# A one-core decoder trunk: five filler products in the router, and the loads of the experts' rows held back to the last six weight chunks

## The chip, the cores and the metric

The kernel runs on one core of a Trainium2 chip. The metric is the device time of the whole program in microseconds (us), lower is better. The engines are TensorE (PE in the profile, PEld for its weight loads), VectorE (DVE), ScalarE (ACT), GpSimd (POOL) and SyncE (SP). Each runs its own list of instructions in order. They meet by semaphores: an instruction can wait until a counter has reached a value, and raises counters when it is done.

## The reference

Two layers over 256 tokens of width 1024. Each layer has a mixer (three token mixers, merged by gates) and then a channel mixer, which is a dense SwiGLU in layer 0 and eight experts in layer 1:

```
def moe_ffn(h, router_w, w1, w3, w2):
    logits = (h @ router_w).astype(jnp.float32)
    vals, idx = lax.top_k(logits, TOP_K_EXPERTS)        # 2 of 8
    probs = jax.nn.softmax(vals, axis=-1)
    gate = jnp.sum(one_hot(idx, N_EXPERTS) * probs[..., None], axis=-2)
    out = jnp.zeros_like(h)
    for e in range(N_EXPERTS):
        out = out + gate[..., e:e + 1] * swiglu(h, w1[e], w3[e], w2[e])
    return out
```

Everything is float32. An expert's three weights are 1024x3584, 1024x3584 and 3584x1024; all eight are 352 MB, and each number of them is read once.

## The kernel before

The program is written out engine by engine. Its parts follow each other in time: mixer of layer 0, dense part, mixer of layer 1, router (about 701 to 711 us), experts (about 711 us to the end).

**Router.** TensorE makes the logits of the 256 tokens (two blocks of 128), line 1293. VectorE picks two experts per token from them (`sel_r`, line 2536, semaphore `picked`). TensorE then counts, with four small products (lines 1312 to 1317), each token's rank at its expert. VectorE turns the rank into a slot and into a 0/1 matrix `pick` for expert 0 (line 2569), and TensorE gathers expert 0's tokens with it (line 1406). Around the rank products, `stay_awake(times)` (line 1300) issues products of 512 columns into a part of PSUM that nobody reads: eight before and four after.

**Experts.** Each expert has 96 slots for tokens. The weights come in chunks of 1 MB, 42 per expert and 336 in all, into a ring of six places (`raw`, `RAW = 6`). SyncE's load of chunk n waits until `used`, the count of chunks that TensorE is done with, has reached n - 5 (line 595). TensorE's products on them are lines 1333 and 1336. The unit of the loop is a stripe of 512 hidden columns: two chunks of w1, two of w3, then two of w2 for the stripe before. In a stripe TensorE first multiplies by w1, then turns the `hid` of the stripe before (line 1364), then multiplies by w3, then by w2, which reads the turned `hidT`. VectorE copies the turned tile from PSUM to `hidT` (line 2591) after the turn. TensorE's products by w2 wait for that copy:

```
def down(n, i, turns, first=False, middle=None):
    pe.wait_ge(S["hidT_copied"], i - DENSE_STRIPES)
```

**Rows of the experts.** Experts 0 to 6 store their 96 rows to a tensor `y_rows` in HBM (GpSimd's queue, line 2835). When the seven are stored, GpSimd issues four indirect DMAs (line 2916), each of which fetches 128 rows of 4 KB, one per token, into `y_back`: first and second choice of two blocks. They raise `y_loaded` by 16 each. VectorE adds them to `x_tok` with four instructions, `add_rows(k, b)` (line 2636). The first of them waits for all four loads, and it stands in VectorE's list ahead of the last stripe of the last expert:

```
if last and rnd == 0:
    add_rows(0, 0)
stripe(i, t, turns + t - 1)
if last:
    hidden(value(dve, i + t + 1 - DENSE_STRIPES), last_hidT)
    if rnd == 0:
        add_rows(0, 1)
        add_rows(1, 0)
```

`stripe` starts with the copy to `hidT` of the stripe before. The last expert's own rows don't go through HBM: they are scattered with a product (lines 1444, 1446), added to `x_tok` (line 2626) and stored (line 666).

Of the kernel before, what the change touches and what calls it, by code (L numbers as in the profile page):

```python
# [37 lines left out]
EXPERTS = 8  # L38
# [13 lines left out]
RAW = 6  # L52
# [7 lines left out]
MOE_CHUNKS = 6 * MOE_STRIPES  # L60
MIX0 = [0, MIX_CHUNKS + DENSE_CHUNKS]
DENSE0 = MIX_CHUNKS
MOE0 = 2 * MIX_CHUNKS + DENSE_CHUNKS
# [62 lines left out]
def trunk(nc, x, gains, w_in, par, w_glu, w_out_a, w_out_b, w_out_c, w_o, rope, slot_ids, ffn_w1, ffn_w3, ffn_w2,  # L126
          router_w, moe_w1, moe_w3, moe_w2, table_store, out):
    with ExitStack() as ctx:
# [3 lines left out]
        def sem(name):  # L132
            return ctx.enter_context(nc.semaphore(name))
# [110 lines left out]
        hi_done, lo_done, used = sem("hi_done"), sem("lo_done"), sem("used")  # L244
# [427 lines left out]
        def _(pe):  # L672
# [149 lines left out]
            def turn_x(b, halves):  # L822

                for half in halves:
                    pe.wait_ge(S["x_added"], 8 + 2 * b + half + 1)
                    for k in range(4 * half, 4 * half + 4):
                        tr = pe.transpose(ps[:, 4 + 2 * b + half, (k % 4) * P:(k % 4 + 1) * P],
                                          x_tok[:, b, k * P:k * P + P], ident[:, :])
                    tr.then_inc(S["hT_ps"], 1)
# [454 lines left out]
            def route():  # L1284

                def logits_of(b):

                    dst = ps[:, 0, b * EXPERTS:(b + 1) * EXPERTS]
                    for k in range(KD):
                        tok = slice(k * P, k * P + P)  # L1290
                        if k % 4 == 0:
                            pe.wait_ge(S["hT_hi_done"], 12 + 2 * b + k // 4 + 1)
                        mm = pe.matmul(dst, y_back[:, b, 0, tok], router_sb[:, k, :], start=b == 0 and k == 0,
                                       stop=k == KD - 1, skip_group_check=True)
                    return mm

                def stay_awake(times):

                    for _ in range(times):
                        pe.matmul(ps[:, 3, :], hT_hi[:, 0, 0:P], hT_hi[:, 0:2, :].rearrange("p k t -> p (k t)"),  # L1300
                                  start=True, stop=True, skip_group_check=True)

                pe.wait_ge(S["router_scaled"], 1)
                logits_of(0)
                pe.wait_ge(S["upper_made"], 1)
                pe.matmul(ps[:, 2, 24:25], upper[:, :], ones[:, 0:1], start=True, stop=True, skip_group_check=True)
                turn_x(1, (1,))
                logits_of(1).then_inc(S["logits_ps"], 1)
                stay_awake(8)
                pe.wait_ge(S["triangle_done"], 2)  # L1310
                pe.wait_ge(S["picked"], 1)
                pe.matmul(ps[:, 2, 0:16], upper_r[:, :], sel_r[:, :, :].rearrange("p b e -> p (b e)"), start=False,
                          stop=False, skip_group_check=True)
                pe.matmul(ps[:, 2, 8:16], ones_r[:, :], sel_r[:, 0, :], start=False, stop=True, skip_group_check=True)
                pe.matmul(ps[:, 2, 16:24], ones_r[:, :], sel_r[:, 0, :], start=False, stop=False,
                          skip_group_check=True)
                pe.matmul(ps[:, 2, 16:24], ones_r[:, :], sel_r[:, 1, :], start=False, stop=True,
                          skip_group_check=True).then_inc(S["rank_ps"], 1)
                stay_awake(4)
# [206 lines left out]
            dense()  # L1526
            mixer(1)
            route()
            experts(0)
            pe.wait_ge(S["most_done"], 1)  # L1530
# [511 lines left out]
        def _(dve):  # L2042
# [137 lines left out]
            def best(layer, b, first, last):  # L2180

                keys = (b + 1) * P
                sc = keybias[:, b, 0:keys]
                work, _, _ = choice_rows(b)
                if b == 1 and first == 0:

                    dve.wait_ge(S["qkT_ps"], 2 * (layer + 1))
                for r in range(first, last):
                    src = sc if r == 0 else work
                    own.then(dve.max(top8[:, :], src))  # L2190
                    if r < TOPK // 8 - 1:
                        own.then(dve.match_replace(work, top8[:, :], src, DEAD))
# [299 lines left out]
            def route():  # L2492
# [18 lines left out]
                dve.wait_ge(S["inv_done"], BLOCKS)  # L2511
                dve.wait_ge(S["logits_ps"], 1)
                lg, shifted_l, ex, gt, eq, rank, keep, _, tmp = (rt[:, k] for k in range(9))
                for b in range(BLOCKS):
                    own.step(dve.tensor_scalar(lg[:, b, :], ps[:, 0, b * EXPERTS:(b + 1) * EXPERTS],
# [185 lines left out]
        def _(pool):  # L2701
# [130 lines left out]
            def store_y(e):  # L2832

                pool.wait_ge(S["y_taken"], 1 + 4 * (e + 1))
                pool.dma_start(y_rows[e * SLOTS:(e + 1) * SLOTS, :], y_sb[:, :]).then_inc(S["rows_stored"], 16)  # L2835
# [75 lines left out]
                    .then_inc(S["xg_loaded"], 16)  # L2911
            store_y(EXPERTS - 2)
            pool.wait_ge(S["rows_stored"], 16 * EXPERTS)
            for k in range(2):
                for b in range(BLOCKS):
                    pool.indirect_dma_start(y_back[:, b, k, :], None, y_rows,
                                            bass.IndirectOffsetOnAxis(row_of_choice[:, k, b:b + 1], 0))\
                        .then_inc(S["y_loaded"], 16)
# [65 lines left out]
```

## Time and profile before

| | us |
|---|---|
| median of 3 runs | 1647.67 |
| lowest, highest | 1647.63, 1649.05 |
| the profiled execution's own time | 1651.2 |
| its span, first to last instruction | 1649.4 |
| mean granted TensorE clock | 0.990 of full |

Busy time over the span, from the page:

```profile
PE 1614.8 (98%) x20940; PEld 1498.3 (91%) x20940; DVE 582.3 (35%) x784; ACT 397.8 (24%) x527; POOL 404.5 (25%) x541
```

"Idle before" in a row is time in which the engine did nothing before the instruction, and the arrow names what ended it. PEclk is the granted clock, where 1.00 is 2.4 GHz and 0.50 is 1.2 GHz. The DMA share is that of the 16 DMA engines.

### The profile page before, as it was taken

Reading aid. Unit: us, or ns where it says so; the run is one execution under the profiler, and the core shown is the slowest. Engines: PE = TensorE matmul, PEld = TensorE weight load, DVE = VectorE, ACT = ScalarE, POOL = GpSimd, SP = SyncE. Lnnn points to the kernel's source line nnn. Section 1 sums busy time; section 2 is a strip of 40 time slices with the busy share of each in tenths; the row PEclk is TensorE's granted clock in tenths of the full one; section 3 lists DMA queues with packets and bytes.
Section 4 is the critical chain, followed back from the end, with each engine's and each line's share of the span. In section 5 each row is a group of like instructions: output and inputs, shape, how many; then the busy total and the mean of one; then the engine's idle time right before and its main releaser. Section 6 shows DMA issues by size and latency. Waiting matters only on the chain.

```text
span 1649.4 us, 46626 instructions
## 1 busy us (share of the span) xinstructions
PE 1614.8 (98%) x20940; PEld 1498.3 (91%) x20940; DVE 582.3 (35%) x784; ACT 397.8 (24%) x527; POOL 404.5 (25%) x541
## 2 busy tenths in 40 slices
PE   8999999999999999999999999999999999999998
PEld 5887888999978788899999999999999999999997
DVE  4799866466568977510000000000000000000002
ACT  4245455544454554510000000000000000000000
POOL 8856900999434523120000000000000000000100
PEclk9899999999999999999999999999999999999999
DMA  8453456556544455389999999999999999999996
GB/s 298 130 177 128 145 176 229 186 195 206 179 154 129 147 173 178 120 293 374 392 387 387 390 391 387 387 387 393 389 387 395 385 389 392 389 386 391 395 394 255
DMA packets 212094, 481.10 MB, mean 292 GB/s; under 512 B 7936, under 2 KB 32640, under 8 KB 211696
## 3 DMA queue, kind: packets, MB, share of 16 engines
q1 hardware_dynamic: 207456, 463.34, 77.4%
q0 software_dynamic: 4064, 14.95, 2.7%
q8 instruction: 122, 2.00, 0.5%
q10 hardware_dynamic: 432, 0.65, 0.1%
q14 instruction: 20, 0.16, 0.0%
HBM read 472.49 MB, written 6.42 MB: 290 GB/s over the span
## 4 chain that ended last, share of the span: by engine, by line
PE 67%; DVE 2%; DMA 1%; ACT 0%; issue 0%; DVEq 0%
PE ps L1336 33%; PE ps L1333 20%; PE ps L676 2%; PE ps L677 2%; PE ps L678 2%; PE ps L1364 2%; DMA raw<-moe_w 1%; PE ps L722 1%; PE ps L723 1%; PE ps L724 1%; DVE w_lo L306 1%; PE ps L912 0%; PE ps L1425 0%; PE ps L1300 0%; PE ps L1406 0%; DVE keybias L2169 0%
## 5 line engine op out<-in xcount | busy, mean ns | idle before, releaser
L1336 PE MATMUL ps<-raw,xgT 128*32 128x128 f32 x5424 | 611.6, 273 | 0.0
L1333 PE MATMUL ps<-raw,xgT 128*32 128x384 f32 x5424 | 604.2, 487 | 1.6 <-DMA raw<-moe_w 1.6
L1336 PEld LDWEIGHTS ps<-raw,xgT 128*32 128x32 f32 x5424 | 587.5, 110 | 0.0
L1336 PE MATMUL ps<-raw,hidT 128*32 128x128 f32 x2640 | 297.5, 273 | 0.0
L1333 PE MATMUL ps<-raw,hidT 128*32 128x384 f32 x2640 | 293.9, 486 | 0.0
L1336 PEld LDWEIGHTS ps<-raw,hidT 128*32 128x32 f32 x2640 | 287.5, 110 | 0.0
L306 DVE TENSOR_TENSOR w_lo<-raw,w_hi 128x2048 fp32r<-128x2048 f32 (+1 forms) x97 | 238.3, 2465 | 114.2 <-ACT w_hi L300 113.6
L2591 DVE COPY hidT<-ps 128x384 f32<-128x384 f32 x55 | 30.7, 558 | 564.1 <-PE ps L1364 564.1
L300 ACT ACTIVATE w_hi<-raw 128x2048 fp32r<-128x2048 f32 (+1 forms) x97 | 185.2, 1910 | 174.9 <-PE ps L678 83.4
L1333 PEld LDWEIGHTS ps<-raw,xgT 128*32 128x32 f32 x5424 | 215.9, 109 | 10.1 <-issue 9.8
L1886 ACT ACTIVATE sil<-ps 128x384 f32<-128x384 f32 (+1 forms) x67 | 33.9, 506 | 736.9 <-PE ps L1336 736.9
L2835 POOL DMA_DIRECT2D y_rows<-y_sb x7 | 3.8, 545 | 618.3 <-ACT y_sb L1976 618.3
L2444 DVE TENSOR_TENSOR hid<-sil,ps 128x384 f32<-128x384 f32 (+1 forms) x67 | 38.5, 574 | 279.6 <-PE ps L1336 277.3
L676 PE MATMUL ps<-w_hi,hT_hi 128*128 128x512 f32 (+1 forms) x264 | 105.7, 401 | 3.9 <-DVE uv L2155 3.2
L1333 PEld LDWEIGHTS ps<-raw,hidT 128*32 128x32 f32 x2640 | 106.8, 109 | 1.0 <-issue 0.2
L677 PE MATMUL ps<-w_lo,hT_hi 128*128 128x512 f32 (+1 forms) x264 | 103.8, 393 | 0.0
L678 PE MATMUL ps<-w_hi,hT_lo 128*128 128x512 f32 (+1 forms) x264 | 103.7, 393 | 0.0
L1224 PE MATMUL ps<-hT_hi,w_hi 128*128 128x256 f32 x336 | 95.2, 283 | 0.0
L1226 PE MATMUL ps<-hT_hi,w_lo 128*128 128x256 f32 x336 | 95.1, 283 | 0.0
L1228 PE MATMUL ps<-hT_lo,w_hi 128*128 128x256 f32 x336 | 95.1, 283 | 0.0
L722 PE MATMUL ps<-hT_hi,w_hi 128*128 128x256 f32 x224 | 64.9, 290 | 2.4 <-DVE w_lo L306 2.4
L676 PEld LDWEIGHTS ps<-w_hi,hT_hi 128*128 128x128 f32 x264 | 50.2, 190 | 16.1 <-DVE uv L2155 3.6
(417 smaller groups left out, 2253.1 us busy)
## 6 DMA issues: line engine op xcount, KB each, us to landing
raw<-moe_w SPq DMA_DIRECT2D x336, 1024.0 KB, 9.8
raw<-w_in SPq DMA_DIRECT2D x44, 1024.0 KB, 5.6
raw<-ffn_w SPq DMA_DIRECT2D x33, 1024.0 KB, 5.3
raw<-w_o SPq DMA_DIRECT2D x8, 1024.0 KB, 4.9
raw<-w_out_a SPq DMA_DIRECT2D x4, 1024.0 KB, 4.8
raw<-w_out_c SPq DMA_DIRECT2D x4, 1024.0 KB, 5.0
raw<-w_out_b SPq DMA_DIRECT2D x4, 1024.0 KB, 4.9
raw<-w_in SPq DMA_DIRECT2D x4, 904.0 KB, 4.8
```

The source lines that it names most:

```text
L300: act.activation(w_hi[:, n % SPLIT, 0:width], raw[:, n % RAW, 0:width], ACT.Copy)\
L306: dve.tensor_tensor(w_lo[:, n % SPLIT, 0:width], raw[:, n % RAW, 0:width], w_hi[:, n % SPLIT, 0:width].bitcast(F32), ALU.subtract)\
L676: pe.matmul(dst, x_hi, hi, start=first, stop=False, skip_group_check=True)
L677: pe.matmul(dst, x_hi, lo, start=False, stop=False, skip_group_check=True)
L678: return pe.matmul(dst, x_lo, hi, start=False, stop=last, skip_group_check=True)
L722: pe.matmul(dst, wh, x_hi[:, k0 + k, :], start=start, stop=False, skip_group_check=True)
L1224: pe.matmul(dst, hi[:, k, cols], hT_hi[:, k, :], start=k == 0 and c == 0, stop=False, skip_group_check=True)
L1226: pe.matmul(dst, lo[:, k, cols], hT_hi[:, k, :], start=False, stop=False, skip_group_check=True)
L1228: mm = pe.matmul(dst, hi[:, k, cols], hT_lo[:, k, :], start=False, stop=k == KD - 1, skip_group_check=True)
L1333: pe.matmul(ps[tile_rows(g), bank, 0:WIDE], x_of(g), w[:, 0:WIDE], start=first, stop=last, skip_group_check=True, tile_position=(0, TILE * g))
L1336: mm = pe.matmul(ps[SLOTS:P, bank, g * P:(g + 1) * P], x_of(g), w[:, WIDE:HALF], start=first and g == 0, stop=last, skip_group_check=True, ...
L2444: dve.tensor_tensor(hid[:, 0:width], sil[:, 0:width], ps[:, 1, 0:width], ALU.mult)\
```

## The change

Two edits. The router issues five products in place of eight between the logits and the rank products. And GpSimd, before the four loads into `y_back`, waits in addition until `used` has reached the end of the experts' chunks less six (`MOE0 + EXPERTS * MOE_CHUNKS - RAW`, that is 330 of the 336 chunks of the experts).

```
@@ -1306,7 +1306,7 @@
                 logits_of(1).then_inc(S["logits_ps"], 1)
-                stay_awake(8)
+                stay_awake(5)
                 pe.wait_ge(S["triangle_done"], 2)
                 pe.wait_ge(S["picked"], 1)
@@ -2911,6 +2911,7 @@
             store_y(EXPERTS - 2)
             pool.wait_ge(S["rows_stored"], 16 * EXPERTS)
+            pool.wait_ge(used, MOE0 + EXPERTS * MOE_CHUNKS - RAW)
             for k in range(2):
                 for b in range(BLOCKS):
                     pool.indirect_dma_start(y_back[:, b, k, :], None, y_rows,
```

On TensorE, in the router, between the logits and the ranks (`x8` is the number of equal instructions in a row):

```order
 L1293 MATMUL ps<-router_sb,y_back 128x8 [waits hT_hi_done]
 L1293 MATMUL ps<-router_sb,y_back 128x8 x3
-L1300 MATMUL ps<-hT_hi 128x512 x8
+L1300 MATMUL ps<-hT_hi 128x512 x5
 L1312 MATMUL ps<-sel_r,upper_r 128x16 [waits picked,triangle_done]
 L1314 MATMUL ps<-sel_r,ones_r 128x8
```

Three products are gone; nothing else changes its place on TensorE.

On GpSimd, the end of its list (lines 2916 and 2917 are the same statement before and after; `xg_tok` are the tokens of the next expert):

```order
 L2909 DMA xg_tok<-table_store,token_of 96x1024 [waits gather_ps,token_done]
 L2835 DMA y_rows<-y_sb 96x1024 [waits y_taken]
-L2916 DMA y_back<-y_rows,row_of_choice 128x1024 [waits rows_stored]
-L2916 DMA y_back<-y_rows,row_of_choice 128x1024 x3
+L2917 DMA y_back<-y_rows,row_of_choice 128x1024 [waits used,rows_stored]
+L2917 DMA y_back<-y_rows,row_of_choice 128x1024 x3
```

No instruction moves on GpSimd; the first of the four loads waits for one semaphore more, and nothing stands behind them.

VectorE's list is the same in both. This is the part of it in the last stripe of the last expert:

```order
L2636 SCALAR_TENSOR_TENSOR x_tok<-y_back,gate_of_choice,x_tok 128x1024 [waits y_loaded]
L2591 COPY hidT<-ps 128x384 [waits hidT_ps]
L2444 TENSOR_TENSOR hid<-sil,ps 128x384 [waits hidT_ps,used,sil_done]
L2591 COPY xgT<-ps 128x384 [waits hidT_ps]
L2636 SCALAR_TENSOR_TENSOR x_tok<-y_back,gate_of_choice,x_tok 128x1024
L2636 SCALAR_TENSOR_TENSOR x_tok<-y_back,gate_of_choice,x_tok 128x1024 [waits acc_done]
```

The addition that waits for the loads stands directly ahead of the copy to `hidT`.

## Rows read from the trace of the kernel before

**Rows 1.** waits of TensorE from 700 us on (us in total, times, longest)

```profile
PE ps L1333 <- DMA raw<-moe_w: 1.6, 1, 1.6
PE ps L1444 <- DVE y_lo L2609: 1.0, 1, 1.0
```

**Rows 2.** stretches (us; busy us of PE, PEld, DVE, ACT, POOL; PEclk, DMA share, GB/s)

```profile
1480.00:1500.00 20.00, 20.00 (x366) 19.63 (x358) 1.11 (x2) 0.49 (x1) 0.00 (x0) 1.00 1.04 392
...
1555.00:1560.00 5.00, 3.44 (x60) 3.04 (x53) 0.56 (x1) 0.49 (x1) 0.00 (x0) 1.00 1.04 404
...
1625.00:1632.00 7.00, 7.00 (x127) 6.63 (x123) 1.83 (x3) 0.00 (x0) 0.00 (x0) 1.00 0.91 363
```

**Rows 3.** in order of time, TensorE around 1557 us (start us, us, engine line op)

```profile
1558.11 0.52 PE L1333 MATMUL ps<-raw,xgT 128*32 128x384 f32 x3 [1.56 <-DMA raw<-moe_w]
```

**Rows 4.** in order of time, GpSimd's queue: first and last of the four loads

```profile
1543.57 1.00 POOL L2916 DMA_INDIRECT y_back<-y_rows,row_of_choice  x1 [6.58 <-DMA y_rows<-y_sb]
...
1547.38 0.94 POOL L2916 DMA_INDIRECT y_back<-y_rows,row_of_choice  x1 [0.30 <-issue]
```

**Rows 5.** the loads into y_back, all four, with their time to landing

```profile
L2916 POOL DMA_INDIRECT y_back<-y_rows,row_of_choice x4: 937/946/1003, 1543.6 to 1547.4; - x4
...
DMA to landing us min/median/max: 7.6/9.3/10.4
```

**Rows 6.** the last weight chunk's issue by SyncE

```profile
L595 SPq DMA_DIRECT2D raw<-moe_w x1: 378/378/378, 1623.1 to 1623.1; - x1
```

**Rows 7.** in order of time, VectorE in the last expert

```profile
1613.08 1.28 DVE L2636 SCALAR_TENSOR_TENSOR x_tok<-y_back,gate_of_choice,x_tok 128x1024 f32<-128x1024 f32 x1
1623.56 0.56 DVE L2591 COPY hidT<-ps 128x384 f32<-128x384 f32 x1 [9.21 <-PE ps L1364]
```

**Rows 8.** in order of time, TensorE in the last expert

```profile
1628.64 0.50 PE L1333 MATMUL ps<-raw,hidT 128*32 128x384 f32 x3
...
1630.14 0.55 PE L1364 MATMUL ps<-ident,hid 128*128 128x128 f32 x3
```

**Rows 9.** the four stores of the result, time to landing

```profile
DMA to landing us min/median/max: 2.9/4.2/4.3
```

**Rows 10.** in order of time, TensorE after a wait in layer 0

```profile
125.69 0.79 PE L676 MATMUL ps<-w_hi,hT_hi 128*128 128x512 f32 x1 [3.16 <-DVE uv L2155]
...
128.84 0.40 PE L677 MATMUL ps<-w_lo,hT_hi 128*128 128x512 f32 x1
```

**Rows 11.** stretches after TensorE's waits that ended at 125.7 and 43.3 us

```profile
125.50:128.50 3.00, 2.81 (x7) 2.24 (x8) 2.86 (x8) 2.81 (x3) 2.68 (x4) 0.50 0.94 270
...
43.00:44.00 1.00, 0.72 (x4) 0.73 (x5) 0.97 (x2) 0.00 (x0) 1.00 (x3) 0.75 1.02 389
44.00:53.00 9.00, 9.00 (x28) 6.52 (x27) 2.72 (x8) 2.43 (x4) 5.35 (x18) 0.50 0.08 30
53.00:54.00 1.00, 1.00 (x4) 0.86 (x3) 1.00 (x2) 0.00 (x0) 1.00 (x1) 0.63 0.03 8
```

**Rows 12.** in order of time, the router

```profile
705.63 3.66 PE L1300 MATMUL ps<-hT_hi 128*128 128x512 f32 x8
...
707.76 0.17 DVE L2536 TENSOR_TENSOR sel_r<-rt 128x16 fp32r<-128x16 f32 x1
...
708.72 0.33 PEld L1312 LDWEIGHTS ps<-sel_r,upper_r 128*128 128x128 f32 x1
...
709.38 0.25 PE L1317 MATMUL ps<-sel_r,ones_r 128*128 128x8 f32 x1
...
709.74 0.18 DVE L2541 TENSOR_TENSOR rt<-ps,sel_r 128x16 f32<-128x16 f32 x1 [1.66 <-PE ps L1317]
...
710.67 0.63 PEld L1406 LDWEIGHTS ps<-pick,h_all 128*128 128x128 f32 x5 [0.44 <-DVE pick L2569]
```

**Rows 13.** stretches of the router

```profile
706.00:707.00 1.00, 1.00 (x3) 0.74 (x3) 0.90 (x8) 0.73 (x1) 0.00 (x0) 0.50 1.00 381
...
709.00:710.00 1.00, 1.00 (x7) 0.88 (x7) 0.22 (x2) 0.00 (x0) 0.00 (x0) 0.95 1.02 408
```

More of the change, by code:

```diff
@@ L1308, in route @@
                 logits_of(1).then_inc(S["logits_ps"], 1)
-                stay_awake(8)
+                stay_awake(5)
                 pe.wait_ge(S["triangle_done"], 2)
@@ L2913, in _ @@
             pool.wait_ge(S["rows_stored"], 16 * EXPERTS)
+            pool.wait_ge(used, MOE0 + EXPERTS * MOE_CHUNKS - RAW)
             for k in range(2):
```

## The prediction

> **What bounds the kernel now.** I read TensorE's waits first. From 700 us on, where the router and the experts stand, TensorE waits twice: 1.6 us for a weight chunk and 1.0 us at the end [rows 1]. The stretches agree: in 1480 to 1500 us TensorE is busy for all 20 us while the DMA engines show a share of 1.04 at 392 GB/s [rows 2]. The experts are bound by TensorE, with a transfer system that has little to spare. So anything that keeps TensorE from working in the experts is paid in full, and a transfer costs nothing as long as nobody waits for it.
>
> The in-order rows show the one gap: at 1558.11 us, 1.56 us of idle time ended by a weight chunk [rows 3]. In the stretch 1555 to 1560 us TensorE is busy for 3.44 of 5 us, and the DMA engines are full [rows 2]. Some 10 us earlier GpSimd had issued its four loads into `y_back`, at 1543.57 to 1547.38 us [rows 4], which landed 7.6 to 10.4 us after their issue [rows 5]. They are 2.1 MB (4 x 128 rows x 4 KB), or 5.3 us at 392 GB/s, and pushed the weight chunks back.
>
> **Edit 2, the wait on GpSimd.** It removes a wait and adds one.
>
> *Removed.* Without 2.1 MB of rows between the weight chunks, the wait of 1.56 us has no cause: it is the only one for a chunk in 336 chunks. I take -1.56 us (between -1.56 and 0, if the chunk had been late anyway).
>
> *When the loads start now.* The awaited count, the end less six, is what SyncE waits for before it loads the very last chunk: chunk 335 needs `used` at 330. That issue is at 1623.1 us [rows 6]. So GpSimd's first load starts there, and the fourth 3.81 us later (1547.38 - 1543.57 [rows 4]), at 1626.9 us. I keep the clock of the old trace here; both ends shift together.
>
> *When they land.* The weight chunks' queue is still full then: the DMA engines' share is 0.91 in 1625 to 1632 us [rows 2], so the rows meet traffic as they did before. The earlier landings were 7.6 to 10.4 us after issue [rows 5]. Middle: 9.0 us, so the fourth lands at 1635.9 us (1634.5 to 1637.3). The nearest row on a quiet system is the result's stores, 2.9 to 4.3 us, half as large [rows 9]: 1629.8 us would be the lowest end.
>
> *Who waits for them.* VectorE's first addition waits for all four, and it stands ahead of the copy to `hidT` in the last stripe of the last expert. Before, it ran at 1613.08 us, when its data had been there for over 50 us, and the copy followed at 1623.56 us, as soon as TensorE had turned the tile [rows 7]. Now VectorE sits at the addition until 1635.9 us. Behind it stand the copy, the `hid` product and all that follows. TensorE can do the w3 products (already under way at 1623.5 us), which end at 1628.64 us, where its first product by `hidT` started [rows 8]. That one needs the copy. The copy ends at landing + 0.1 us (handoff, a guess from the 0.03 to 0.1 us between engines elsewhere) + 1.28 us (addition) + 0.56 us (copy) [rows 7] = 1637.8 us; with a handoff of 0.1 us TensorE goes on at 1637.9 us. **Idle: 1637.9 - 1628.6 = 9.3 us** (7.9 to 10.7 with the landings of rows 5; 3.2 from 1629.8 us). Nothing covers it: TensorE has no other work in its list, and what follows (w2 of stripe 5, the turn at 1630.14 us [rows 8], the last w2) is a chain. The other additions and `hid` of the last stripe fit beside TensorE's 1.3 us of w2 products ahead of that turn and the ones behind it, so I count them at nothing.
>
> *The clock after the idle time.* In layer 0 TensorE waited 3.16 us until 125.69 us [rows 10], and the granted clock stood at 0.50 (1.2 GHz) from 125.5 to 128.5 us [rows 11]; the product of 512 columns took 0.79 us at first and 0.40 us at 128.84 us [rows 10]. So work restarted at half clock for some 3.2 us, and half of that, 1.6 us, is lost. The idle time here is three times as long, so I expect the same: **+1.6 us**. Ends: 0 (1.56 us of idle time left the clock at 1.00 [rows 2, 3]) and +5.0 (after a wait that ended at 43.3 us the clock was low until 53.6 us, under sparser work [rows 11]; half of 10 us). What is left of TensorE's work is about 11 us, dense, which speaks for the short one.
>
> **Edit 1, five products for eight.** The eight run at clock 0.50 in 705.6 to 709 us [rows 12, 13], at 0.43 us each (512 columns at 1.2 GHz). `sel_r` is there at 707.93 us (707.76 + 0.17 [rows 12]), but the rank products follow at 709.05 us, when the eight are through: TensorE's filler is late by 1.1 us. Five end at 705.7 + 2.15 = 707.85 us, so the wait is now for `sel_r`. The most that can be won is thus 709.74 - 708.65 = 1.1 us at VectorE's next instruction. But the clock is still low, and it came back only at about 709.05 us: the first rank product's weights take 0.33 us [rows 12] and must wait for `picked`, and the four follow at double the spacing of 0.11 us seen at full clock. That puts the last of them near 708.0 + 0.33 + 3 x 0.22 = 709.0 us instead of 709.38 us, and VectorE's next instruction at 709.3 instead of 709.74 us. The four fillers behind them (1.18 us) stay ahead of the gather, which waits for `pick` by 0.44 us already [rows 12]. I take **-0.45 us**. Ends: -1.1, and +1.7: if the thinner stretch makes the clock stay low for another 3.4 us (as long as it was low here, 705.7 to 709.05 us), half of it is lost in the gather. The gain, if any, goes through to the end, since TensorE bounds what follows and the six places are full.
>
> **Sum.** -1.56 - 0.45 + 9.3 + 1.6 = **+8.9 us**. The profiled execution took 1651.2 us (span 1649.4) and would take 1660.1 (span 1658.3). It stands 3.5 us above the median of the runs; from the median 1647.67 us the forecast is **1656.6 us**, 0.54% slower.
>
> **Rivals.**
>
> *A. The rows land quickly.* The last chunks drain the weight queue in just this time: the share falls from 1.04 to 0.91 in the end [rows 2]. At 4.3 us to landing [rows 9] the fourth is there at 1631.2 us, the copy ends at 1633.1 us, the idle time is 4.6 us and the clock still costs 1.6: +4.2, or 1651.9 us. Against it: the rows are twice as large as those stores and met 7.6 us at least. The Trainium skill ("DMA: Bandwidth & Descriptors", on the anatomy of one DMA by the software path) puts one such transfer at 2.0 us plus its bytes at 436 GB/s; by that 512 KB would take 3.2 us, and the sum would be 1650.8 us. Rows 5, at two to three times that, do not agree while weights stream.
>
> *B. The clock comes back late*, as after 43.3 us: 5.0 us lost instead of 1.6, or landings at their slow end (+1.4): 1658 to 1661.4 us. For it: the longer idle time. Against it: dense work, and the low stretches of 3.2 us after 125.7 us [rows 11] and 3.4 us in the router [rows 12, 13].
>
> *C. Faster than before.* The place is the same copy: if the four loads had landed by 1628.6 - 1.9 = 1626.7 us, TensorE would not wait at all, and only -1.56 - 0.45 = -2.0 us would be left: 1645.7 us. But the fourth is only issued at 1626.9 us. This needs GpSimd's issue and the transfer in 3.6 us from 1623.1 us, against 3.81 us for the issues alone [rows 4]. The point from which it is faster is an idle time under 2.0 us: landing by 1628.7 us.
>
> *D. The router loses*: clock low on, +1.7 in place of -0.45: 1658.8 us.
>
> **How the numbers follow.** Forecast 0.66; A 0.12; B 0.13; D 0.05; C 0.03; 0.01 for no difference. The range reaches from 1652.0 (A with a little of the clock) to 1661.0 us (most of B). 0.2%, about what a measurement of this kernel can tell from no change, is 3.3 us: faster 0.02, same 0.03 (the rest of C and the quick end of A), slower 0.95.
>
> **What would show it.** TensorE's waits after: a new one on `hidT` or its copy of 8 to 11 us at about 1626 us of the new time, and none for a chunk in the 1550s. On VectorE the first addition starts some 12 us after GpSimd's first load, with the copy right behind it. The granted clock is 0.50 at the restart and back after some 3 us. In the router five products, and the gather starts 0.3 to 1.1 us earlier. It would be wrong if the addition did not hold the copy back, if the loads landed in under 5 us, or if the clock stayed up.

## The result

The changed kernel takes 1656.09 us (median of 6 runs, 1653.58 to 1657.91), against 1647.8 us before (6 runs on the same chip). The ratio is 1.0052 with a 95% interval of 1.0041 to 1.0062: slower by 8.3 us. The forecast was 1656.6 us.

TensorE's waits from 700 us on, in the kernel after (us in total, times, longest us). It answers to [rows 1]:

```profile
PE ps L1333 <- DVE hidT L2591: 9.5, 1, 9.5
PE ps L1444 <- DVE y_lo L2609: 1.0, 1, 1.0
PE ps L1312 <- DVE sel_r L2536: 0.2, 1, 0.2
```

The wait for a weight chunk is gone, and one of 9.5 us for the copy to `hidT` (line 2591) has come.

VectorE and GpSimd in the last expert, in order of time (start us, us, engine line op), to be read beside [rows 4, 7]:

```profile
1632.38 1.29 DVE L2636 SCALAR_TENSOR_TENSOR x_tok<-y_back,gate_of_choice,x_tok 128x1024 f32<-128x1024 f32 x1 [23.39 <-DMA y_back<-y_rows,row_of_choice]
1633.58 0.55 DVE L2591 COPY hidT<-ps 128x384 f32<-128x384 f32 x1
```

```profile
1619.65 1.00 POOL L2917 DMA_INDIRECT y_back<-y_rows,row_of_choice  x1 [85.22 <-PE ps L1336]
...
1623.46 0.94 POOL L2917 DMA_INDIRECT y_back<-y_rows,row_of_choice  x1 [0.30 <-issue]
```

VectorE's first addition stood waiting for 23.39 us, until the last of the four loads had landed (1623.46 + 8.9 = 1632.4 us). The copy follows it at once. TensorE's turn of the tile, before and after:

```profile
1622.98 0.55 PE L1364 MATMUL ps<-ident,hid 128*128 128x128 f32 x3
```

```profile
1618.81 0.55 PE L1364 MATMUL ps<-ident,hid 128*128 128x128 f32 x3
```

Before, the copy started 0.6 us after the start of that turn; now it starts 15 us after it. The loads' own times, against [rows 5]:

```profile
L2917 POOL DMA_INDIRECT y_back<-y_rows,row_of_choice x4: 937/946/1002, 1619.7 to 1623.5; - x4
...
DMA to landing us min/median/max: 7.3/7.3/8.9
```

TensorE after the wait, in order of time, and the stretches around it (us; busy us of PE, PEld, DVE, ACT, POOL; PEclk, DMA share, GB/s):

```profile
1634.19 0.86 PE L1333 MATMUL ps<-raw,hidT 128*32 128x384 f32 x3 [9.45 <-DVE hidT L2591]
...
1634.83 0.86 PE L1333 MATMUL ps<-raw,hidT 128*32 128x384 f32 x3
...
1636.91 0.90 PE L1364 MATMUL ps<-ident,hid 128*128 128x128 f32 x3
1637.74 0.52 PE L1333 MATMUL ps<-raw,hidT 128*32 128x384 f32 x3
...
1638.09 0.50 PE L1333 MATMUL ps<-raw,hidT 128*32 128x384 f32 x3
```

```profile
1625.00:1627.00 2.00, 0.00 (x0) 0.00 (x0) 0.00 (x0) 0.00 (x0) 0.00 (x0) 1.00 1.02 418
1628.00:1634.00 6.00, 0.00 (x0) 0.00 (x0) 1.62 (x2) 0.00 (x0) 0.00 (x0) 0.50 0.34 134
1634.00:1637.00 3.00, 2.81 (x25) 2.12 (x26) 0.59 (x2) 0.00 (x0) 0.00 (x0) 0.50 0.00 0
1638.00:1640.00 2.00, 2.00 (x42) 2.00 (x38) 1.97 (x3) 0.00 (x0) 0.00 (x0) 1.00 0.00 0
```

The groups of three products that stood 0.32 us apart stand 0.64 us apart from 1634.19 us on, at clock 0.50; from 1637.74 us on they are back to 0.32. The clock had fallen while TensorE stood idle. From the first product by `hidT` to the first behind the turn it is 3.55 us, against 1.98 us before (1630.62 - 1628.64 us in the old trace), so 1.57 us were lost to the clock.

**Where the time went.** Three instants cut each trace: the first filler of the router (line 1300), the first product on an expert's chunk (line 1333) and the first scatter product (line 1444). Each is the start of that instruction in the order of time.

| stretch, us | before | after | difference |
|---|---|---|---|
| start to first filler | 705.63 | 702.12 | -3.51 |
| router, to the first chunk product | 8.78 | 9.74 | +0.96 |
| experts, to the first scatter product | 925.52 | 935.19 | +9.67 |
| tail, to the end of the span | 9.47 | 9.15 | -0.32 |
| span | 1649.4 | 1656.2 | +6.8 |

The experts' +9.67 us are 9.45 (wait) + 1.57 (clock) - 1.56 (the chunk's wait) = 9.46, with 0.2 us left over: idle time is counted from the end of the product before, and products overlap, so from start to start TensorE was held a little longer than 9.45 us.

The first line has nothing to do with the change. Two stretches of layers 0 and 1, before:

```profile
264.00:273.00 9.00, 6.84 (x41) 6.07 (x40) 6.65 (x10) 7.21 (x11) 0.79 (x2) 0.81 0.42 157
506.00:516.00 10.00, 7.62 (x51) 7.42 (x50) 9.31 (x30) 3.90 (x6) 5.68 (x3) 0.83 0.35 105
```

and after:

```profile
264.00:273.00 9.00, 6.84 (x55) 6.16 (x54) 7.06 (x11) 6.79 (x9) 2.86 (x2) 1.00 0.43 157
506.00:516.00 10.00, 7.60 (x69) 7.35 (x70) 9.48 (x23) 5.36 (x8) 3.77 (x2) 1.00 0.34 105
```

TensorE is busy for the same time in both, but before its clock was at half speed for part of each (0.81 and 0.83 on average) and it got through fewer products (41 against 55, and 51 against 69); after, the clock was not low. These two low stretches lasted 3.4 us each; at half speed that is 1.7 us of work each, 3.4 us of the 3.51. Which low stretches occur, and where, differs between profiles of the same instructions, and so does their cost: with 17.1 us of low clock ahead of the router in both, the first filler started at 702.12 us in the changed kernel and at 698.19 us in the one with five fillers alone (below), whose instructions up to there are the same. The total times of one kernel spread over several us (1639.7 to 1651.4 for the kernel before in 29 runs of one series); the low stretches are a likely part of that, which is not shown run by run. The stretches of the table are therefore the better measure where small effects matter, and totals are for the large ones. One of the 26 runs of the kernel before in another series took 3305 us, twice as long as the others, and stands in none of the ratios.

### The profile page after: what moved, and what is told of

The parts are those of the page before. It is cut to its first block, busy times and chain, and to the rows that moved or that the text cites. A ratio compares the mean times of both kernels' runs of the same rounds, so it can differ in the third digit from the quotient of the medians.

```text
span 1656.2 us, 46621 instructions
## 1 busy us (share of the span) xinstructions
PE 1614.4 (97%) x20937; PEld 1497.0 (90%) x20937; DVE 579.1 (35%) x784; ACT 397.9 (24%) x527; POOL 406.9 (25%) x541
## 4 chain that ended last, share of the span: by engine, by line
PE 67%; DVE 2%; DMA 1%; issue 0%; ACT 0%; POOL 0%; POOLq 0%; DVEq 0%
PE ps L1336 33%; PE ps L1333 20%; PE ps L676 2%; PE ps L678 2%; PE ps L677 2%; PE ps L1364 2%; PE ps L722 1%; PE ps L724 1%; PE ps L723 1%; DVE w_lo L306 1%; DMA y_back<-y_rows,row_of_choice 1%; PE ps L912 0%; PE ps L1425 0%; PE ps L1406 0%; DVE keybias L2169 0%
## 5 line engine op out<-in xcount | busy, mean ns | idle before, releaser
L1224 PEld LDWEIGHTS ps<-hT_hi,w_hi 128*128 128x128 f32 x336 | 64.5, 192 | 0.3
```

Of the source, the lines that this page charges most:

```text
L1224: pe.matmul(dst, hi[:, k, cols], hT_hi[:, k, :], start=k == 0 and c == 0, stop=False, skip_group_check=True)
```

## Experiments

All variants are of the kernel before or of the changed one, as told. "Router", "experts" and "tail" are the stretches of the table above. The kernel before had 925.52 us in the experts, or 923.96 without its wait for a chunk. Two variants leave the loads as they were, and their experts took 925.98 us (five fillers alone, 1.5 us of waits for chunks) and 926.21 us (no filler, 1.8 us); without the waits that is 924.4 us for each. So half a microsecond between two profiles' experts says nothing. Each ratio is against runs of the kernel before in the same series; the medians of those runs were 1647.0, 1645.7 and 1647.9 us in three series, so a variant's median alone tells less than its ratio.

**The loads' wait alone.** Eight fillers, and:

```
+            pool.wait_ge(used, MOE0 + EXPERTS * MOE_CHUNKS - RAW)
```

> Edit 2 alone, with eight fillers in the router. Theory 1 (VectorE's first addition holds the copy to hidT back): TensorE waits 9 to 10 us for the copy, the restart at half clock costs 1.6 us, the wait for a chunk of 1.6 us is gone: +9.4 us, about 1657 us. Theory 2 (the router's clock makes part of the loss: 6.8 us low after against 3.4 before): without edit 1 the low stretch in the router is 3.4 us again, so this kernel is 0.5 to 1.5 us faster than the changed one. If edit 1 gains what I forecast (-0.45 us), this kernel is 0.45 us slower than the changed one.

Measured: median 1657.84 us, ratio 1.0068 (1.0053 to 1.0082). Experts 935.11 us. TensorE's waits:

```profile
PE ps L1333 <- DVE hidT L2591: 9.6, 1, 9.6
PE ps L1444 <- DVE y_lo L2609: 1.0, 1, 1.0
PE ps L1312 <- DVE sel_r L2536: 0.4, 1, 0.4
```

So edit 2 alone makes the whole loss in the experts (935.11 against 935.19 with both). The router took 7.82 us in this profile, with the clock at full speed throughout it, 1.9 us less than the changed kernel's 9.74.

**Five fillers alone.**

```
-                stay_awake(8)
+                stay_awake(5)
```

> Edit 1 alone. As forecast before: -0.45 us, 1647.2 us. By the trace after (clock low for 6.8 us from the first filler on): from the first filler to the first product on a weight chunk 9.8 us instead of 8.8, so +1.0 us, 1648.7 us. If the low stretch is a matter of chance from run to run, this profile shows 3.4 or 6.8 us and the runs spread in steps of 1.7 us.

Measured: 1647.81 us, ratio 1.0004 (0.9990 to 1.0019), no difference that the runs can tell. In this profile too the clock stayed up, and the router took 7.81 us, with five fillers as with eight (7.82). The rows of the kernel with five (first) and with eight (second) show why:

```profile
698.19 1.40 PE L1300 MATMUL ps<-hT_hi 128*128 128x512 f32 x5
700.65 0.25 PE L1312 MATMUL ps<-sel_r,upper_r 128*128 128x16 f32 x1 [1.05 <-DVE sel_r L2536]
...
701.09 1.18 PE L1300 MATMUL ps<-hT_hi 128*128 128x512 f32 x4
```

```profile
698.40 2.08 PE L1300 MATMUL ps<-hT_hi 128*128 128x512 f32 x8
...
701.30 1.18 PE L1300 MATMUL ps<-hT_hi 128*128 128x512 f32 x4
```

At full clock eight fillers take 2.08 us from the first's start, and `picked` comes later than that. Whichever number there is, TensorE waits for VectorE (1.05 us before line 1312 with five, 0.4 us with eight). The second set of fillers starts 2.90 us behind the first in both. At full clock the number does nothing.

**No filler at all ahead of the ranks** (`stay_awake(0)`).

> Edit 1 driven to its end: no filler at all between the logits and the ranks, the loads as before. If fewer fillers lengthen the low clock (6.8 us after against 3.4 before), this one shows 6.8 us or more from the router on, and the router's length is 9.8 us or more against 8.8: +1 to +2.5 us in total. If the low clock is chance, the router takes 7.8 us (nothing low) to 8.8 us, as with five or eight.

Measured: 1645.89 us, ratio 1.0009 (0.9993 to 1.0024). The clock was low for 6.8 us from the end of the last logits (702.7 us) on, and from there to the first chunk product it took 9.5 us, against 8.6 us between the same instants in the kernel before. The low clock is as the first theory has it, but the runs can't tell a loss in the total.

**The router in all profiles.** The twelve kernels with fillers make a small sample, six with each number:

| fillers ahead | router, us, in six profiles | low clock in it |
|---|---|---|
| eight | 7.82, 7.82, 7.82, 8.52, 8.59, 8.78 | 0, 0, 0, 3.4, 3.4, 3.4 us |
| five | 7.81, 7.81, 9.44, 9.74, 9.89, 9.93 | 0, 0, 3.4, 6.8, 6.8, 6.8 us |

In the profile with 9.44 us the clock fell only in the gather, behind the fillers. When the clock fell at the fillers, eight of them had 3.4 us of low clock (3 of 3) and five had 6.8 us (3 of 3). The means are 8.2 and 9.1 us. The falls at the fillers came at about the same place in both groups, 0.1 to 0.9 us behind the first filler with eight and 0.3 to 0.7 us with five, so that place does not explain the difference. In these profiles fewer fillers go with 0.9 us more in the router, through the clock; three falls against three are few, and the totals of five fillers alone don't show it.

**The addition behind the copies.** Eight fillers, GpSimd waits for all but six chunks, and on VectorE:

```
-                    if last and rnd == 0:
-                        add_rows(0, 0)
                     stripe(i, t, turns + t - 1)
                     if last:
                         hidden(value(dve, i + t + 1 - DENSE_STRIPES), last_hidT)
                         if rnd == 0:
+                            add_rows(0, 0)
                             add_rows(0, 1)
```

> Edit 2 alone as in loads_only, but VectorE's first addition stands behind the copies and the product of the last stripe. Theory 1: TensorE's wait of 9.5 us and its low clock go. Landing at 1632.4 us (trace after), then three additions (3.8 us) end at 1636.3, where y_lo was due at about 1634.5: the end is late by 1 to 2 us, and the 1.6 us wait for a chunk is gone: 1646.5 to 1648.5 us. Rival (the late traffic itself costs): the last chunks, now behind 2.1 MB of rows, come late and TensorE waits for them: 1650 us or more.

Measured: 1644.4 us, ratio 0.9991 (0.9980 to 1.0002). Experts 925.14 us: the wait of 9.5 us and the low clock are gone, though the first load is issued 0.84 us behind TensorE's turn as in the changed kernel (1616.13 and 1615.29 us here, 1619.65 and 1618.81 us there) and the loads take as long (7.3 to 8.9 us). This is what shows the cause. TensorE's waits, then VectorE, then TensorE:

```profile
PE ps L1444 <- DVE y_lo L2609: 1.8, 2, 1.2
```

```profile
1615.88 0.56 DVE L2591 COPY hidT<-ps 128x384 f32<-128x384 f32 x1 [10.40 <-PE ps L1364]
...
1628.88 3.80 DVE L2636 SCALAR_TENSOR_TENSOR x_tok<-y_back,gate_of_choice,x_tok 128x1024 f32<-128x1024 f32 x3 [5.28 <-DMA y_back<-y_rows,row_of_choice]
1632.60 0.55 DVE L2606 TENSOR_TENSOR y_lo<-ps,y_hi 96x384 fp32r<-96x384 f32 x1
```

```profile
1633.49 0.47 PE L1444 MATMUL ps<-y_hi,pickT 96*128 96x512 f32 x1 [1.18 <-DVE y_lo L2609]
```

The copy to `hidT` follows the turn at once. The three additions now end at 1632.6 us, and the scatter waits 1.18 us for `y_lo`, which accounts for the 1.2 us above 923.96. No chunk was waited for, so the rival, the late traffic as such, costs TensorE nothing here.

**Clock and idle time apart.** Both edits, and 42 products by the identity in TensorE's list ahead of the first product by `hidT` in the last stripe:

```
 def down(n, i, turns, first=False, middle=None):
+    if middle is not None:
+        for _ in range(42):
+            pe.matmul(ps[:, 7, 0:P], ident[:, :], ident[:, :], start=True, stop=True, skip_group_check=True)
     pe.wait_ge(S["hidT_copied"], i - DENSE_STRIPES)
```

> Both edits, and in TensorE's list 42 products of 128 columns by the identity (9 us of work) just ahead of the first product that reads hidT in the last stripe; they fill the time in which TensorE waits for VectorE's copy. Theory 1: the wait for the copy shrinks from 9.5 us to about 0.5 us, the time lost stays the same, and the clock stays at full speed: from the first product on a weight chunk to the first scatter product 1.6 us less than in the changed kernel (935.2), 933.6 us. Rival: the slow restart is not a matter of idle time: 935.2 us. With five fillers in the router: its length is 7.8 us if the clock doesn't fall there, 8.8 or more if it does.

The fillers (each product stands as two in the profile), and the stretches with and behind them:

```profile
1625.67 9.64 PE L1371 MATMUL ps<-ident 128*128 128x128 f32 x84
```

```profile
1625.00:1635.00 10.00, 10.00 (x97) 9.80 (x89) 1.47 (x2) 0.00 (x0) 0.40 (x1) 1.00 0.61 245
1635.00:1640.00 5.00, 4.97 (x82) 4.42 (x85) 3.33 (x5) 0.00 (x0) 0.00 (x0) 1.00 0.01 3
```

Measured: experts 933.71 us against 935.19, 1.5 us less; the clock stays at 1.00. TensorE had 9.6 us of filler to do, up to 1635.31 us, and its first product by `hidT` started at 1635.34 us; VectorE's copy had ended at 1635.28 us. So the 9.5 us are idle time set from outside, and about 1.5 us on top are the clock. (In the total, 1657.75 us, this can't be seen among the spread of the low stretches elsewhere.)

**When the loads start.** Both edits, with 8 in place of `RAW` (6):

> Both edits, with the wait for all but eight chunks instead of six, two chunks (5.3 us) earlier. Theory 1 (the landing of the fourth load sets the copy): the wait for the copy shrinks by the same 5.3 us, from 9.5 to 4.2 us, give or take 1 us for another traffic; the clock falls for 1.6 us or not. Total 1649.5 to 1651.5 us. Rival (the late traffic as such): the wait hardly moves with two chunks.

```profile
PE ps L1333 <- DVE hidT L2591: 8.1, 1, 8.1
```

```profile
L2917 POOL DMA_INDIRECT y_back<-y_rows,row_of_choice x4: 933/943/999, 1611.9 to 1615.7; - x4
...
DMA to landing us min/median/max: 8.1/10.1/12.8
```

Measured: 1655.5 us, experts 933.47 us. The wait shrank by 1.4 us only, to 8.1. The loads were issued at 1611.9 to 1615.7 us, 5.3 us earlier against TensorE's turn, as planned. But the fourth landed 12.8 us after its issue and not 8.9. Theory 1, which had forecast a wait of 4.2 us and at most 1651.5 us, was wrong in this: landing is no fixed time behind the issue, and the rival's outcome, a wait that hardly moves, came nearer.

**Half the rows.** The changed kernel with two loads instead of four; VectorE's four additions all read these, so the second choice's rows are missing from the result:

```
-            for k in range(2):
+            for k in range(1):
                 for b in range(BLOCKS):
                     pool.indirect_dma_start(y_back[:, b, k, :], None, y_rows,
```

> The changed kernel, but GpSimd issues only the two loads of the first choice (1.05 MB in place of 2.1 MB), and VectorE's four additions, unchanged in number and place, all read those; so the second choice's rows are left out of the result. The changed kernel's second load was issued 2.5 us before its fourth and landed after 7.3 us. If a load's own latency sets the landing: the second lands at the same 7.3 us, 4.1 us earlier than the fourth (1628.3 against 1632.4 on the old trace), and TensorE's wait for the copy shrinks from 9.5 to 5.4 us. If the drain of all bytes sets it (the last chunks and the rows end together, as in the kernel with eight chunks to go): 1.05 MB less at about 400 GB/s are 2.6 us, wait 6.8 us.

```profile
PE ps L1333 <- DVE hidT L2591: 6.9, 1, 6.9
```

```profile
L2917 POOL DMA_INDIRECT y_back<-y_rows,row_of_choice x2: 952/976/999, 1615.2 to 1616.5; - x2
...
DMA to landing us min/median/max: 7.2/8.0/8.8
```

Measured, in the one run made: the wait is 6.9 us; the drain of the bytes had it at 6.8, a fixed latency at 5.4. Half the bytes take 2.6 us off. Together with the former experiment: near the end the rows share the DMA engines with the last chunks, and the last row lands when nearly all bytes are through. That holds for the end only. With twelve and with 24 chunks to go, below, more bytes still stood to be moved, and yet the loads took 7.0 to 9.1 us. Why the slowest took 12.8 us with eight chunks to go (in both kernels with eight) stays open. In the changed kernel the DMA share is 1.02 up to 1627 us and 0.34 on average over 1628 to 1634 us; the rows were there at 1632.4. (The experts took 933.65 us here, since the clock stayed low for longer; see rival B below.)

**Earlier loads.** With 12 (eight fillers, one stripe earlier) and with 24 (five fillers) in place of 6:

> Edit 2 with the wait for all but twelve chunks, one stripe (16.3 us) earlier; eight fillers. Theory 1: the loads land about 16 us earlier than in the changed kernel, near 1616 us by its trace, before VectorE's copy is due at 1619.5, so there is no wait on the copy and none for a chunk (the weight queue is at its shortest here, 8.7 us to landing against a slack of about 14): -1.6 us, 1646.1 us. Rival: if the 2.1 MB of rows always push a chunk late, the 1.6 us wait comes back later in the stream: 1647.7 us.

> Both edits, with the wait for all but 24 chunks, four stripes before the end. The loads then land some 45 us before they are needed, and the 2.1 MB meet the weight queue at 9.5 us to landing. Theory 1: no wait for the copy and at most a few tenths for a chunk: 924.0 to 924.8 us from the first product on a chunk to the first scatter product, against 925.5 before. Rival (2.1 MB of rows always cost a chunk its 1.6 us): 925.5 us.

TensorE's waits for a chunk, 12 first, then 24:

```profile
PE ps L1333 <- DMA raw<-moe_w: 0.7, 2, 0.4
```

```profile
PE ps L1333 <- DMA raw<-moe_w: 1.4, 1, 1.4
```

Measured: 1645.83 us, ratio 0.9995 (0.9983 to 1.0007), experts 925.01 us; and 1645.94 us, 1.0001 (0.9985 to 1.0018), experts 925.48 us. Neither waits for the copy. But both still wait for chunks, 0.7 and 1.4 us. The forecasts, none for 12 and at most a few tenths for 24, were wrong in this, and with 24 the rival's 925.5 us came out: 2.1 MB of rows that fall between chunks cost TensorE about what they cost before the change (1.56 us, and 1.5 and 1.8 us in the two variants with the loads as before), and only closer to the end is it less.

**Both cures.** Eight fillers, the addition behind the copies, and 8 or 12 in place of 6:

> Eight fillers; GpSimd waits for all but eight chunks, and VectorE's first addition stands behind the copies of the last stripe. The kernel with all but eight chunks landed its rows 1.7 us earlier, seen from the last turn, than with all but six. VectorE then ends its three additions before y_lo is due, so the 1.2 us that add_after lost are won back. From the first product on a chunk to the first scatter product: 924.0 us (before without its wait for a chunk) to 924.6; if the last chunks now come late to TensorE, 925 us or more. Total: 1.5 us under the kernel before, which is less than these runs can tell.

> As the former, with all but twelve chunks. VectorE's addition is no longer in the way in any case; what is left is what gate12 showed, two waits for a chunk, 0.7 us together: 924.7 us in the experts. If 2.1 MB of rows cost TensorE about the same wherever they fall, this kernel is at 924.7 to 925.5, no better than gate12.

With 12, TensorE's waits for a chunk:

```profile
PE ps L1333 <- DMA raw<-moe_w: 0.2, 1, 0.2
```

Measured: with 8, 1646.21 us, ratio 0.9992 (0.9979 to 1.0004), experts 924.47 us with a chunk wait of 0.4 us. With 12, 1645.19 us, ratio 0.9983 (0.9972 to 0.9994), experts 924.28 us, less than the 924.7 us or more that was forecast. The second is faster than the kernel before by an amount that its interval tells from nothing, about 0.17%. The stretch of the experts accounts for 1.2 us of it (1.2 to 1.9 against the three profiles with the loads as before), which lies inside the interval (1.0 to 4.6 us); the ratio itself stands for 2.8 us.

## Why the prediction was right, and where it missed

- **What bounds the kernel.** Held. TensorE's 9.5 us of new idle time went into the total in full.
- **The wait for a chunk goes: -1.56 us.** Held in the changed kernel: no such wait is left. The price of the rows is smaller near the end, and the series with 24, 12 and 6 chunks to go (1.4, 0.7 and 0 us) shows it. In each of the seven profiles with such a wait, the first one ends 10 to 18 us after the first load's issue, wherever the loads stand; that ties it to the rows.
- **When the loads start, and when they land.** The fourth was issued 3.81 us after the first, as worked out. The landing was taken at 9.0 us and measured at 8.9. The number was right, but the thought behind it, a latency of 7.6 to 10.4 us behind the issue, was not the whole, so the number was in part luck: with two chunks more to go the same load took 12.8 us, and with half the rows the second took 8.8 us where the second of four had taken 7.3. At the very end the bytes still to be moved set it. One delay had been put at nothing: GpSimd's first load started 0.74 us after SyncE's last issue (1619.65 - 1618.91 us) and not with it.
- **Idle time: 9.3 us.** Measured 9.45, by small errors that nearly cancel: the loads started 0.7 us later than taken, the landing was 0.1 us quicker, addition and copy overlapped so that the way from landing to TensorE took 1.8 us and not 2.0, and TensorE's work ahead of it ended 0.3 us after 1628.64 us. The chain was landing, addition, copy, first product, as forecast. Moving the one addition in VectorE's list removed it.
- **The clock after the idle time: +1.6 us.** Measured 1.57 by the rows and 1.5 by the fillers. The row it was taken from, a restart after 3.16 us of waiting, fits one after 9.45 us. That the short end came out was in part luck: of the four profiles with such a wait, three lost 1.4 to 1.6 us and one 2.8 us (rival B below).
- **Five fillers: -0.45 us.** This step failed in sign. The trace after has +0.96 us in the router. The rows of the router, beside [rows 12, 13]:

```profile
702.12 2.21 PE L1300 MATMUL ps<-hT_hi 128*128 128x512 f32 x5
...
704.25 0.17 DVE L2536 TENSOR_TENSOR sel_r<-rt 128x16 fp32r<-128x16 f32 x1
...
704.54 0.29 PEld L1312 LDWEIGHTS ps<-sel_r,upper_r 128*128 128x128 f32 x1 [0.93 <-issue]
...
705.20 0.35 PE L1317 MATMUL ps<-sel_r,ones_r 128*128 128x8 f32 x1
...
705.42 2.05 PE L1300 MATMUL ps<-hT_hi 128*128 128x512 f32 x4
705.66 0.18 DVE L2541 TENSOR_TENSOR rt<-ps,sel_r 128x16 f32<-128x16 f32 x1 [1.10 <-PE ps L1317]
...
707.27 4.44 PE L1406 MATMUL ps<-pick,h_all 128*128 128x96 f32 x30
```

```profile
703.00:704.00 1.00, 1.00 (x4) 0.51 (x2) 0.90 (x10) 0.23 (x1) 0.47 (x1) 0.50 0.68 260
708.00:709.00 1.00, 1.00 (x7) 1.00 (x7) 0.00 (x0) 0.00 (x0) 0.00 (x0) 0.50 0.00 0
709.00:710.00 1.00, 1.00 (x10) 1.00 (x9) 0.00 (x0) 0.00 (x0) 0.00 (x0) 0.87 0.00 0
```

Up to VectorE's next instruction, the step as worked out came true: it starts 3.54 us after the first filler, against 4.11 us before (709.74 - 705.63), 0.57 us earlier. But the clock did not come back. It was low for 6.8 us instead of 3.4, so that the four fillers behind the ranks took 2.05 us instead of 1.18 and held the gather, which needs `pick` at 706.54 us, until 707.27. The gather's own products then ran slowly too. That was rival D, whose price of +1.7 us was somewhat high, and which had a chance of 0.05. In the twelve profiles it occurred in three of six with five fillers and in none of six with eight. The error was to take one low stretch, seen once, as a fixed part of the router, and to count the fillers as mere waiting. (The gather did not start 0.3 to 1.1 us earlier either: it came 5.15 us after the first filler, against 5.04 us before.) The Trainium skill ("TensorE: Matmul & The Clock Gate", in its part on the clock gate) says that low speed is the default, that activity releases it, and that the moment differs from run to run. The profiles agree with the last two: in the experts the clock was at 0.50 after TensorE had stood idle and came back 3.5 us after it had work again, and in the router it was low for 0, 3.4 or 6.8 us with the same instructions. That low speed is the default is not tested by any run here.

- **The sum.** +8.9 us forecast, +8.3 us measured. The sum of the stretches that the change touches is +10.6 us in the two profiles (0.96 + 9.67), of which the missed router term is 1.4 us. The medians don't show it, since they average over runs in which the router's clock was up (the expected mean cost is 0.9 us) and their own uncertainty is about 1.7 us. That forecast and median lie 0.6 us apart is thus in part luck: the router's term had the wrong sign, and such an agreement is finer than the runs can show.
- **Rival A** (a quick landing) fell. The loads took 7.3 to 8.9 us. By the Trainium skill's fit for one such transfer ("DMA: Bandwidth & Descriptors", anatomy of one DMA) 512 KB would take 3.2 us, an estimate. No run here came near it while chunks were streaming; the quickest of these loads took 7.0 us.
- **Rival B** (a late return of the clock) did not occur in the changed kernel: the clock was back 3.5 us after the restart, and 3.1 and 2.8 us after it in the loads' wait alone and with eight chunks to go. It does exist: with half the rows the clock stayed low for 5.7 us behind a shorter wait, 6.9 us, and the experts took 2.8 us more than the wait accounts for (933.65 - 923.96 - 6.9). **Rival C** would have needed the rows before GpSimd had issued them.

## What to carry to other kernels

Before a transfer is put off, look for the instruction that waits for it, and for what stands behind that in its engine's list: here an addition without any urgency held a copy on which TensorE depended. Of the variants here, only the one that moved the first reader back and held the loads to the last twelve chunks was faster than the kernel before by more than its interval, and barely so. Where the clock's low stretches come by chance, compare the same stretch of several profiles rather than totals, and don't take filler work away on the strength of one profile.

## What the hardware showed that I had not expected

- A load of 512 KB beside a full stream took 7.0 to 9.1 us to land with six, twelve or 24 chunks to go, 7.6 to 10.4 us in the kernel before, and up to 12.8 us with eight, for which no cause was found. At the very end the last row landed when nearly all bytes were through: half the rows took 2.6 us off the wait.
- Ahead of the program's last microseconds, the stretches of low clock lasted 3.41, 6.83 or 10.24 us, at places that change between runs of the same instructions.
- 2.1 MB of rows in a stream that has little to spare cost TensorE 1.4 to 1.8 us in waits for chunks when their loads are issued some 105 or 75 us before the end, 0.2 to 0.7 us some 40 us before it, and nothing behind the last turn but one.
- Left open: why the clock stays low longer with five fillers than with eight. That fewer fillers keep it down would fit the six falls at the fillers, but three against three are few.
